# Mixer A of a hybrid decoder step: paired denominators, mirrored ones, a longer ring of weights and two engines for the query copies

## The diff under test

- The two units f = 0 and f = 1 of one query half form a pair. The values of f = 1 have their ones ahead of the values, so its denominator lands on partitions 0 to 63. Two Ln write the upper and the lower half of one 128-partition tile, and one Exp(-x) serves both. VectorE's two multiplies follow that one Exp.
- Exp weights of mixer A go to a ring of four tiles, and `values` comes three steps after `scores`.
- Units write their output to a ring of three banks (3 to 5), in the last stretch of five (3 to 7); the projections of this stage have two banks (6, 7) and no longer three.
- The bf16 copies of the projected queries of stretches 1 to 3 are made by VectorE, which goes on to the cosine product of the same tile; ScalarE made them before.
- The copy of mixer A's values is made in two instructions, and GpSimd writes the ones of f = 1 once per sequence.

```diff
     def xbank(self):
         self.x += 1
-        return 5 + self.x % 3
+        return 6 + self.x % 2 if self.narrow else 5 + self.x % 3
...
+        it["by"] = "dve" if k == 6 and kind == "Q" and t else "act"
         self.add("z", 1.73, bank=self.xbank(), **it)
...
-                    same = dict(s=s, k=6, t=t, j=j, qh=qh, f=f, u=u, blocks=(bp,))
+                    same = dict(s=s, k=6, t=t, j=j, qh=qh, f=f, u=u, ob=3 + u % (5 if t == 3 else 3), blocks=(bp,))
...
-            if len(self.pend) > 2:
+            if len(self.pend) > (3 if self.narrow else 2):
                 self.values(self.pend.pop(0))
...
         if st["final"] and st["k"] == 6:
-            job = dict(st, q=self.q, of="a")
-            self.q += 1
+            if st["f"] == 0:
+                self.pair_q = self.q
+                self.q += 1
+            job = dict(st, q=self.pair_q, of="a")
             self.add("ln", **job)
-            self.jobs.append(job)
+            if st["f"]:
+                self.jobs.append(dict(job, ob0=self.ob0))
+            self.ob0 = st["ob"]
...
+        def weights_of(it):
+            return PTA[it["p"] % 4] if it["k"] == 6 else PT[it["p"] % 3]
...
                 if k == 6:
-                    act.copy(V[0][:, b0:b0 + 4, :, 0:64], PB(it["bank"]).rearrange("p (b h e) -> p b h e", b=4, h=2)
-                             ).then_inc(*E.hit("vcopy", (s, k, i)))
+                    src = PB(it["bank"]).rearrange("p (b h e) -> p b h e", b=4, h=2)
+                    act.copy(V[0][:, b0:b0 + 4, 0, 0:64], src[:, :, 0, :])
+                    act.copy(V[0][:, b0:b0 + 4, 1, 64:128], src[:, :, 1, :]).then_inc(*E.hit("vcopy", (s, k, i)))
                     return
...
-                    src = PB(3 + it["u"] % 2)[64:128, :]
+                    src = PB(it["ob"])[64:128, :] if f == 0 else PB(it["ob"])[0:64, :]
...
                 if q >= 2:
-                    act.wait_ge(*E.at("nm", q - 2))
-                act.activation(out=rden[q % 2][0:64, :], in_=src, func=AF.Ln).then_inc(*E.hit("lnd", q))
+                    act.wait_ge(*E.at("nm", (q - 2, 1)))
+                act.activation(out=rden[q % 2][64 * f:64 * f + 64, :], in_=src, func=AF.Ln
+                               ).then_inc(*E.hit("lnd", (q, f)))
...
-                q = it["q"]
-                act.wait_ge(*E.at("lnd", q))
-                act.activation(out=rden[q % 2][0:64, :], in_=rden[q % 2][0:64, :], func=AF.Exp, scale=-1.0
+                q, n = it["q"], 128 if it["of"] == "a" else 64
+                act.wait_ge(*E.at("lnd", (q, n // 64 - 1)))
+                act.activation(out=rden[q % 2][0:n, :], in_=rden[q % 2][0:n, :], func=AF.Exp, scale=-1.0
                                ).then_inc(*E.hit("rden", q))
...
-                dve.wait_ge(*E.at("zb", r))
+                if it["by"] == "act":
+                    dve.wait_ge(*E.at("zb", r))
+                else:
+                    dve.wait_ge(*E.at("inproj", r))
+                    dve.wait_ge(*E.at("rot", r - 2))
+                    dve.tensor_copy(zb[r % 2], PB(it["bank"])).then_inc(*E.hit("zb_dve", r))
...
-                dve.tensor_tensor(oaT[f * 64:f * 64 + 64, 2 * qh:2 * qh + 2, :, t, j * 128:(j + 1) * 128],
-                                  PB(3 + it["u"] % 2)[0:64, :].rearrange("p (a b n) -> p a b n", a=2, b=2),
-                                  rd.rearrange("p (a b n) -> p a b n", a=2, b=2), op=ALU.mult
-                                  ).then_inc(*E.hit("nm", q))
+                for f in range(2):
+                    r = slice(64 * f, 64 * f + 64)
+                    dve.tensor_tensor(oaT[r, 2 * qh:2 * qh + 2, :, t, j * 128:(j + 1) * 128],
+                                      PB(it["ob"] if f else it["ob0"])[r, :].rearrange("p (a b n) -> p a b n", a=2, b=2),
+                                      rden[q % 2][r, :].rearrange("p (a b n) -> p a b n", a=2, b=2), op=ALU.mult
+                                      ).then_inc(*E.hit("nm", (q, f)))
```

More of the change, by code:

```diff
@@ L134, in __init__ @@
         self.p = self.u = self.x = self.q = self.r = self.kq = self.sg = self.h = self.fb = self.nid = self.sv = 0
+        self.narrow = False
         self.slots = []
@@ L263, in steps @@
                                         u=u, first=i == 0, final=i == 1))
-        return [dict(st, s=s, k=k) for st in out]
+        return [dict(st, s=s, k=k, ob=3 + st["u"] % 2) for st in out]
     def steps_a(self, s, t):
@@ L394, in phase_a @@
             self.merge(s, 0, h)
+        self.narrow = True
         for t in range(4):
@@ L659, in build_once @@
     c_sin = dram("c_sin", [128, SEQ], F32, IN)
-    c_sinkl = dram("c_sinkl", [128, 128], BF16, IN)
+    c_sinkl = dram("c_sinkl", [128, 256], BF16, IN)
     xs_d = dram("xs", [NS, D_MODEL], F32, IN)
@@ L693, in build_once @@
         g1b = A.alloc(1024, F32)
-        sinkl = A.alloc(128, BF16)
+        sinkl = A.alloc(2 * 128, BF16).rearrange("p (f e) -> p f e", f=2)
         sinkr = A.alloc(16, F32)
@@ L726, in build_once @@
         PT = [region(82 + i, 512, BF16) for i in range(3)]
+        PTA = [region(70 + i, 512, BF16) for i in range(4)]
         rden = [region(85 + 2 * i, 512, F32) for i in range(2)]
@@ L865, in _ @@
             s_turn = [it for it in ITEMS if it["what"] == "turn" and it["kind"] == "x0" and it["i"] == 16][0]
-            q_of = {it["u"]: it["q"] for it in ITEMS if it["what"] == "ln" and it["of"] == "a"}
+            q_of = {it["u"]: (it["q"], it["f"]) for it in ITEMS if it["what"] == "ln" and it["of"] == "a"}
             def project(it):
@@ L881, in rotate @@
                 claim(it["bank"], "t2", r)
-                pe.wait_ge(*E.at("zb", r))
+                pe.wait_ge(*E.at("zb" if it["by"] == "act" else "zb_dve", r))
                 pe.matmul(PB(it["bank"]), rotT, zb[r % 2], start=True, stop=True).then_inc(*E.hit("rot", r))
@@ L973, in values @@
                     waited["ones", s, k] = True
-                    pe.wait_ge(*E.at("ones", (s, VSLOT[k])))
+                    pe.wait_ge(*E.at("ones", (s, 6 if k == 6 else VSLOT[k])))
                 piece = (s, k, 3) if k == 6 else (s, k - k % 2, it["blocks"][-1] // 2 if k < 2 else 7)
@@ L978, in values @@
                     pe.wait_ge(*E.at("vcopy", piece))
-                b = 3 + u % 2
+                b = it["ob"]
                 O = PB(b)
@@ L984, in values @@
                         h0 = it["qh"] * 4 + 8 * it["f"]
-                        pe.matmul(O.rearrange("p (h n) -> p h n", h=4), sinkl,
+                        pe.matmul(O.rearrange("p (h n) -> p h n", h=4), sinkl[:, it["f"], :],
                                   esb[:, h0:h0 + 4][:, :, None].broadcast_to([128, 4, 128]), start=True, stop=False)
                 pe.wait_ge(*E.at("exp", p))
-                pt = PT[p % 3]
+                pt = weights_of(it)
                 Vk = V[VSLOT[k]]
@@ L1025, in branch_a @@
                 if oc == 0:
-                    pe.wait_ge(*E.at("nm", oa_done[it["s"], g]))
+                    pe.wait_ge(*E.at("nm", (oa_done[it["s"], g], 1)))
                 claim(it["bank"], "ma", (G, oc))
@@ L1157, in s_new_values @@
                               stop=False)
-                    pe.matmul(O[:, :, 8 * f:8 * f + 8], sinkl,
+                    pe.matmul(O[:, :, 8 * f:8 * f + 8], sinkl[:, 0, :],
                               esb[:, 8 * f:8 * f + 8][:, None, :].broadcast_to([128, 16, 8]), start=False, stop=True)
@@ L1300, in exps @@
                 n = 256 if it["form"] == "c" else 512
-                dst = PT[p % 3][:, 0:n]
+                dst = weights_of(it)[:, 0:n]
                 act.activation(out=dst, in_=PB(p % 3)[:, 0:n], func=AF.Exp, scale=0.125).then_inc(*E.hit("exp", p))
@@ L1309, in first_out @@
                 act.wait_ge(*E.at("pv", it["p"]))
-                act.copy(dst, PB(3 + u % 2).rearrange("p (b h i) -> p b h i", b=2, h=2)).then_inc(*E.hit("ev", u))
+                act.copy(dst, PB(it["ob"]).rearrange("p (b h i) -> p b h i", b=2, h=2)).then_inc(*E.hit("ev", u))
             def log_den(it):
-                q = it["q"]
+                q, f = it["q"], 0
                 if it["of"] == "a":
+                    f = it["f"]
                     act.wait_ge(*E.at("pv", it["p"]))
-                    src = PB(3 + it["u"] % 2)[64:128, :]
+                    src = PB(it["ob"])[64:128, :] if f == 0 else PB(it["ob"])[0:64, :]
                 else:
@@ L1410, in _ @@
                     turned(it)
-                elif what == "z":
+                elif what == "z" and it["by"] == "act":
                     z_copy(it)
@@ L1547, in add_out @@
                 ends["ad"] = u
-                dve.tensor_tensor(ov, PB(3 + u % 2).rearrange("p (b h i) -> p b h i", b=2, h=2), ov,
+                dve.tensor_tensor(ov, PB(it["ob"]).rearrange("p (b h i) -> p b h i", b=2, h=2), ov,
                                   op=ALU.add).then_inc(*E.hit("ad", u))
@@ L1552, in scale_out @@
                 q = it["q"]
-                rd = rden[q % 2][0:64, :]
```

(28 more changed lines are left out.)

## The computation

```python
def _banded_attention(q, k, v, sink):            # L in blocks of 128, SPAN = 128
    ...
    s = jnp.einsum('nbqhgd,nbkhd->nbhgqk', qb, k_band, preferred_element_type=jnp.float32) * (Dh ** -0.5)
    mask = ((dist >= 0) & (dist <= SPAN))[None] & (key_pos >= 0)[:, None, :]
    s = jnp.where(mask[None, :, None, None], s, NEG_INF)
    lse = _lse(s, None if sink is None else sink[:, :, None])
    p = jnp.exp(s - lse[..., None])
    o = jnp.einsum('nbhgqk,nbkhd->nbqhgd', p.astype(v.dtype), v_band)
...
def _prompt_layer(x, ...):
    qa, ka, va, qb, kb, vb, gate_a, gate_b = _project(x, pos, norm1_g, w_in)   # rmsnorm, x @ w_in, rotary
    oa, _ = _banded_attention(qa, ka, va, sinks.reshape(N_KV_A, GROUP_A))
    ...                                          # mixer B: three dilated groups, merged by denominators
    m = gate_a * (oa @ w_pa) + gate_b * (ob @ w_pb)
    x = x + m @ w_o
    return x + (silu(gu[..., :D_FF]) * gu[..., D_FF:]) @ w_down
```

## The kernel as it stood

| what | value |
|---|---|
| median of 3 runs | 2488.31 us |
| the profiled execution, slowest core | 2490.38 us |
| its profiled span | 2488.9 us (cores 2463.4 to 2488.9) |
| TensorE busy | 2248.6 us, 90% |
| VectorE busy | 1036.4 us, 42% |
| ScalarE busy | 1040.2 us, 42% |
| GpSimd busy | 434.2 us, 17% |
| share of the chain that ended last: TensorE, DMA, issue, VectorE, ScalarE | 75%, 7%, 6%, 6%, 5% |

### One profiled run, no edit

How to read it: one execution, slowest core, us unless ns; L and a number is a source line. 1 busy time by engine, 2 the same in 40 slices (tenths; PEclk the granted TensorE clock), 3 DMA queues, 4 the chain that set the end, 5 groups by cost and what they waited for, 6 DMA issues and landing times.

```text
span 2488.9 us, 37517 instructions; the slowest of 8 cores (2463.4 to 2488.9 us)
## 1 busy us (share of the span) xinstructions
PE 2248.6 (90%) x12258; PEld 1151.6 (46%) x12496; DVE 1036.4 (42%) x1464; ACT 1040.2 (42%) x1818; POOL 434.2 (17%) x329
## 2 busy tenths in 40 slices
PE   3896888899999999989989998879999998999897
PEld 1564545444444444444446654544444443444343
DVE  4555665423133143142144775543214566414322
ACT  4553479944235135125135548993213212322211
POOL 2353432110010010020054542211001002001000
PEclk9998999999999999999999999999999998999999
DMA  7778863247567576565755769124557788885342
GB/s 210 106 114 117 125 99 61 68 144 242 181 220 236 181 230 240 178 254 186 186 156 149 169 172 170 52 94 172 197 183 251 221 254 258 243 254 196 138 149 82
DMA packets 95178, 431.62 MB, mean 173 GB/s; under 512 B 11538, under 2 KB 47234, under 8 KB 68034
## 3 DMA queue, kind: packets, MB, share of 16 engines
q1 hardware_dynamic: 86338, 371.47, 47.9%
q0 software_dynamic: 8656, 57.74, 13.9%
HBM read 441.54 MB, written 144.79 MB: 236 GB/s over the span
## 4 chain that ended last, share of the span: by engine, by line
PE 75%; DMA 7%; issue 6%; DVE 6%; ACT 5%; SPq 1%; POOL 1%; DVEq 0%; ACTq 0%; POOLq 0%
PE pbank L1069 23%; PE pbank L1083 11%; PE pbank L874 9%; PE pbank L1017 8%; PE pbank L1029 4%; PE pbank L1053 4%; PE pbank L901 3%; DMA arena<-wb_b 2%; DMA pb<-arena 2%; PE pbank L941 2%; ACT arena L1327 2%; DVE arena L1565 1%; PE pbank L1097 1%; PE pbank L985 1%; PE pbank L883 1%
## 5 line engine op out<-in xcount | busy, mean ns | idle before, releaser
L1069 PE MATMUL pbank<-arena 128*128 128x512 bf16 x2754 | 616.3, 382 | 15.8 <-DVE arena L1495 10.8
L1069 PEld LDWEIGHTS pbank<-arena 128*128 128x128 bf16 x2816 | 274.6, 98 | 345.0 <-issue 27.3
L874 PE MATMUL pbank<-arena 128*128 128x512 bf16 x1307 | 321.5, 388 | 24.8 <-DVE arena L1495 18.5
L1083 PE MATMUL pbank<-arena 128*128 128x512 bf16 x1376 | 305.9, 380 | 7.6 <-DMA arena<-wb_b 4.9
L1591 DVE TENSOR_TENSOR arena<-pbank,arena 128x512 bf16<-128x512 f32 x176 | 121.5, 691 | 431.8 <-PE pbank L1069 379.5
L1908 POOL TENSOR_TENSOR arena<-arena 128x512 bf16<-128x512 f32 x64 | 82.5, 1293 | 1162.6 <-DVE arena L1575 1162.6
L1232 ACT ACTIVATE arena<-arena 128x1024 bf16<-128x1024 f32 (+1 forms) x99 | 104.0, 1051 | 390.8 <-DVE arena L1600 279.7
L1343 ACT ACTIVATE arena<-pbank 128x512 f32<-128x512 f32 x176 | 105.0, 597 | 364.4 <-PE pbank L1069 362.9
L1302 ACT ACTIVATE arena<-pbank 128x512 bf16<-128x512 f32 (+1 forms) x400 | 235.6, 594 | 34.5 <-PE pbank L951 29.1
L1017 PE MATMUL pbank<-arena 128*128 128x512 bf16 x1005 | 230.3, 379 | 2.8 <-DVE arena L1575 1.7
L1083 PEld LDWEIGHTS pbank<-arena 128*128 128x128 bf16 x1408 | 137.1, 98 | 171.8 <-issue 9.3
(11 more groups left out here) (147 smaller groups left out, 2740.9 us busy)
## 6 DMA issues: line engine op xcount, KB each, us to landing
arena<-wb_b SPq DMA_DIRECT2D x184, 1024.0 KB, 6.7
arena<-xp SPq DMA_DIRECT2D x64, 512.0 KB, 10.1
sb<-cb SPq DMA_DIRECT2D x32, 1022.0 KB, 10.7
wb_b<-wb POOLq DMA_DIRECT2D x23, 1024.0 KB, 14.0
yp<-arena POOLq DMA_DIRECT2D x32, 512.0 KB, 3.5
arena<-wb_b SPq DMA_DIRECT2D x16, 768.0 KB, 5.3
arena<-cb SPq DMA_DIRECT2D x96, 128.0 KB, 5.4
arena<-wa POOLq DMA_DIRECT2D x10, 1024.0 KB, 13.0
```

What stands on the lines that cost most here:

```text
L874: mm = pe.matmul(PB(it["bank"]), w[:, c8, it["c0"]:it["c0"] + 128], hT[:, c8, t * 512:(t + 1) * 512], start=(c8 == 0), stop=(c8 == 7))
L1069: mm = pe.matmul(PB(bank), w[:, c8, c0 + (fc % 2) * 128:c0 + (fc % 2 + 1) * 128], h2T[:, c8, :], start=(c8 == 0), stop=(c8 == 7))
L1083: mm = pe.matmul(PB(it["bank"]), aT[:, 8 * part + f, j * 128:(j + 1) * 128], w[:, f, :], start=(part == 0 and f == 0), stop=(part == 2 and ...
```

## Timing with the edit

Change in run time: -0.82%.

The changed kernel takes 0.9918 of the time before, with a 95% interval of 0.9891 to 0.9945: about 20 us off 2488 us (14 to 27). Its profiled execution took 2464.15 us, with a span of 2462.6 us on the slowest core; the eight spans lie between 2440.0 and 2462.6 us.

What follows compares the result with a forecast made beforehand. The prediction took ScalarE to bound mixer A, with TensorE the limit after the change except in the last stretch. Savings of 13 and 4 us, less under 1 us for split copies, made 16 per sequence, 32 in all: 2456 us, range 2441 to 2474.

Steps and rivals of the forecast that it cites:

- TensorE's waits are all for an output bank: Mixer A, 400 to 480 us: all 10.9 us TensorE waits are for a bank VectorE's multiply frees, behind ScalarE's reciprocal.
- ScalarE binds where the change acts: Mixer A, 400 to 480 us: ScalarE is the limit, busy 75.65 of 80 us, TensorE 68.72.
- TensorE was the limit as forecast: Mixer A after the change: ScalarE's work falls to about 61 us, below TensorE's 68.7, so TensorE becomes the limit.
- The gain of 13 us in the first three stretches of each sequence: Mixer A's first three stretches, some 138 us: 13 us saved per sequence, at 8 of 80 us.
- Eight of 80 us: Mixer A's first three stretches: of 10.9 us of TensorE waits in 80 us, 8 are taken as recoverable.
- the three steps within which a pair's bank must come free: Mixer A: a pair's bank has 3.6 us to come free, the work between takes over 3; at times missed behind projections.
- the predicted way to slower: Mixer A's pairs: first head's bank held longer, 0.3 us more wait for 64 pairs, 2508 us; chance of slower 0.05.
- The gain of 4 us in the last stretch: Mixer A's last stretch, bound by ScalarE before and after: 64 to 56 instructions, 8 x 0.52 = 4 us saved.
- copies cost VectorE 8 us in 80 and leave slack: Mixer A: VectorE takes about 12 query copies at some 0.69 us, 8 us on top of 42, and keeps slack.
- phase B starts that much earlier and keeps it: Phase B, after mixer A: bound by TensorE, it starts earlier by the time saved.
- The total: Whole kernel: 16 us saved for each sequence, 32 in all, giving 2456 us; faster by over 0.3% had chance 0.87.
- the 1 us for each sequence taken off for the split value copies: Copy of mixer A's values, now in two instructions: a cost of under 1 us.

## Looking back

### Why the prediction came out as it did

**The main cause of the outcome.** The kernel became 20 us faster (ratio 0.9918) because TensorE waits less at the hand-offs of mixer A: 3.2 us in a stretch of 512 tokens and not 6.1. The third output bank and the longer lag, put into the old kernel alone, brought the two mixer A stages from 355.1 to 344.1 us; moving the query copies from ScalarE to VectorE alone brought 346.3 us; both together 338.9 us, which is 16.2 of the 19.3 us that the whole change gave in these stages. The pairing with its shared Exp adds the last 3.1 us, all of it from the last stretch of each sequence.

**That TensorE's waits are all for an output bank** that VectorE's multiply frees, behind ScalarE's reciprocal: right. With the lag and the banks alone, put into the old kernel, this wait was gone from the middle stretches.

**That ScalarE binds where the change acts**: half right, and this is the step behind the missed size of the mechanism. In a middle stretch ScalarE was busy 44.2 of 47.0 us, near the limit and not at it. With a lag of three and a third bank, and all its 81 instructions, the stretch took 44.8 us, with ScalarE busy for 43.8. So 2.2 of the 2.9 us that the change gave in a middle stretch were to be had without taking a single instruction from it. The prediction counted the slack as nothing and credited only removed work. Removed work counts too: the eight query copies moved to VectorE, with a lag of two and two banks, brought the stretch to 45.2 us. The two overlap: 11.0 and 8.8 us alone over both stages, 16.2 us together. Once the whole change was in, TensorE was the limit as forecast, with 40.9 of 44.1 us beside ScalarE's 36.5. Where ScalarE truly bound, the last stretch, slack gave nothing (38.2 to 38.4 us with the tail, 37.5 to 37.6 before).

**The gain of 13 us in the first three stretches of each sequence**: too large. It measured 7.4 and 7.6 us. Eight of 80 us were taken as recoverable, that is 4.7 in a 47 us stretch (over the 138 us it would be 13.8, which was put as 13); 2.9 were. The reason given for taking less than all, the three steps within which a pair's bank must come free, was right in kind: 1.9 of the 3.2 us left are this wait. The other 1.3 us were in no term: projections on two banks (0.7 us) and rotations behind VectorE's copy (0.6 us). The first stretch gave only 1.4 to 1.6 us. Without the pairing, the stretches were shorter still (43.3 to 44.0 us beside 44.1 to 44.3), so holding the first head's bank costs 0.1 to 0.9 us in a stretch: the predicted way to slower, real but small.

**The gain of 4 us in the last stretch**: right for the second sequence (37.5 to 33.7 us), wrong for the first (37.6 to 37.1). There the ring of five banks gives the first pair banks 4 and 5, which the pair just before had filled; TensorE stood 2.7 us for the multiply of that pair and then ran at half clock for 3.4 us. With the order shifted so that the stretch begins with bank 6, as in the second sequence, the first sequence's last stretch also came to 33.7 us.

**That copies cost VectorE 8 us in 80 and leave slack**: right. Eight copies took 5.5 us in a stretch of 44.1 us (687 ns each), and VectorE was busy 29.6 us.

**That phase B starts that much earlier and keeps it**: right, as far as the scatter of the rest lets one see. The stages gave 19.3 us and the mean span of the cores fell by 21.1 us.

**The total**: 32 us were forecast and about 20 measured. Of the difference in the stages (32 less 19.3), 11 us are the first three stretches of both sequences and 3.5 us the last stretch of the first; the 1 us for each sequence taken off for the split value copies, which lie ahead of the stages, goes the other way.

### What to carry to other kernels

An engine that is busy for 94% of a stage need not be its limit: ask first how many buffers lie between it and its partners, since one more step of lag and one more bank gave 11.0 of the 19.3 us here, with no instruction removed. When a result is shared between two tiles, both stay held until the later one is done. Here sharing gave 6.2 us in the two stretches in which the engine was full and cost 3 us in the six in which it was not. When a ring changes its length in mid-stream, check for every sequence which slot the first item after the change falls on and who used that slot last.

### What the runs showed of the hardware

The distance from one ScalarE instruction to the next differs with what stands next to what. In the last stretch, with no projections, the start-to-start times of 512-element instructions repeat to 0.01 us over all eight cores: exp from PSUM and then reciprocal from SBUF 0.49, reciprocal and then exp 0.52, two exps in a row (both from PSUM) 0.49, exp and then Ln (both from PSUM too) 0.60 to 0.62, Ln and then exp 0.62. Two reciprocals of 64 partitions side by side were 0.64 apart, and the exp ahead of and behind them 0.62 and 0.65. Taking one lone reciprocal out of a pair's work gave 0.51 us (4.48 to 3.97), and setting two side by side instead of apart cost 0.39 us. Why the neighbours' distances grow from 0.49 and 0.52 was not found; the first of the two reciprocals is also the only one of these instructions that signals no semaphore, and no run keeps that apart from the order. The Trainium skill, in "ScalarE: Activation LUTs", section "What ACT_TABLE_LOAD costs", has 186 ns + 0.833 ns an element for an instruction with immediate scale and bias, and an overlap of about 93 ns for neighbours; by it a start-to-start time would be about 0.52 us as an estimate. The traces agree for an exp beside a lone reciprocal (0.49 and 0.52) and for two exps in a row (0.49), and not for the other neighbours (0.60 to 0.65), where the instructions themselves took 0.59 to 0.63 us.

Whether the granted clock falls after a stand of TensorE is not settled by the length of the stand alone. In the changed kernel it stood 2.7 us at an unlucky bank (after two stands of 1.2 us in the 8 us before), and the clock of all eight cores then fell to half for 3.4 us; with the bank order shifted, the clock stayed at 1.00 through the same 20 us. With the same order and a lag of two, the stand was 2.72 or 2.73 us in every core, and the clock fell in four and stayed up in four; it cost 1.1 to 1.5 us where it fell. With the lag and the banks alone in the old kernel the stand was 1.95 us in every core, and the clock fell in two, whose stretch took 39.0 us where the others took 38.2.
